# A decoder trunk on one core: the embedding's gate panels loaded once and kept, and the first gathered tile's embedding placed ahead of the dense tiles'

**Profile.** One profiled execution on the slowest core, in us unless ns is written; L12 is line 12 of the kernel. 1 busy time (PEld: TensorE's weight loads), 2 busy tenths in 40 slices (PEclk: granted clock), 3 DMA queues, 4 the chain that ended last, 5 costly groups with the idle time before them and its releaser, 6 DMA issues. The chain is left out here.

```text
span 4200.5 us, 42966 instructions
## 1 busy us (share of the span) xinstructions
PE 3749.1 (89%) x15498; PEld 2773.6 (66%) x15498; DVE 2620.8 (62%) x5356; ACT 805.7 (19%) x1631; POOL 1874.8 (45%) x1714
## 2 busy tenths in 40 slices
PE   8889998978999999994797899989789999999937
PEld 7546787867666666651685467878676666666516
DVE  4765215747677676877657652167476777768776
ACT  2243302225000000000222433022240000000002
POOL 6101103775555555556471020047654554545563
PEclk9889999999999999997898999999899999999968
DMA  3201134548999999999722011445589999999997
GB/s 104 110 31 41 57 140 114 127 119 292 410 409 406 409 405 410 407 404 391 281 83 111 31 41 67 140 121 121 141 291 409 410 409 406 409 409 407 405 382 273
DMA packets 333955, 1063.93 MB, mean 253 GB/s; under 512 B 79152, under 2 KB 96176, under 8 KB 312496
## 3 DMA queue, kind: packets, MB, share of 16 engines
q0 software_dynamic: 184320, 537.08, 34.8%
q1 hardware_dynamic: 132368, 505.22, 31.8%
q10 hardware_dynamic: 17056, 18.88, 1.3%
HBM read 1025.27 MB, written 35.78 MB: 253 GB/s over the span
## 5 line engine op out<-in xcount | busy, mean ns | idle before, releaser
L1665 PE MATMUL bank<-v_tile,shared 128*128 128x512 f32 x2048 | 908.5, 598 | 40.6 <-DVE shared L2045 38.3
L2104 POOL DMA_INDIRECT u_rows<-in_peer_u,idx_all x512 | 653.8, 1277 | 592.6 <-DVE act_u L2003 476.8
L2015 DVE SCALAR_TENSOR_TENSOR x<-v_rows,act_w,x 128x1024 f32<-128x1024 f32 x512 | 657.7, 1285 | 345.0 <-DMA v_rows<-in_peer_v,idx_all 327.1
L2104 POOL DMA_INDIRECT v_rows<-in_peer_v,idx_all x512 | 570.3, 1114 | 412.9 <-DVE x L2015 319.6
L2003 DVE CUSTOM_DVE_ANT_0 u_rows<-u_rows,h 128x1024 f32<-128x1024 f32 x512 | 610.6, 1222 | 186.7 <-DMA u_rows<-in_peer_u,idx_all 184.0
L1665 PEld LDWEIGHTS bank<-v_tile,shared 128*128 128x128 f32 x2048 | 393.2, 192 | 494.5 <-issue 444.3
L2114 POOL DMA_INDIRECT first_cells<-first_gate,cell_all x256 | 414.5, 1619 | 579.8 <-DVEq L1995 466.8
L1653 PE MATMUL bank<-hT,bT 128*128 128x256 f32 x2048 | 454.3, 381 | 0.0
L1653 PEld LDWEIGHTS bank<-hT,bT 128*128 128x128 f32 x2048 | 390.8, 191 | 71.5 <-issue 21.9
L1557 PE MATMUL bank<-hT,ring 128*128 128x256 f32 x1536 | 341.0, 384 | 14.2 <-PEq L150 14.2
L1557 PEld LDWEIGHTS bank<-hT,ring 128*128 128x128 f32 x1536 | 294.4, 193 | 55.7 <-issue 15.8
(11 more groups left out here) (377 smaller groups left out, 4810.6 us busy)
## 6 DMA issues: line engine op xcount, KB each, us to landing
v_tile<-in_peer_v SPq DMA_DIRECT2D x256, 512.0 KB, 7.5
ring<-in_w_in_panels SPq DMA_DIRECT2D x76, 1024.0 KB
bT<-in_peer_ut SPq DMA_DIRECT2D x128, 512.0 KB, 8.0
ring<-in_peer_w_query SPq DMA_DIRECT2D x32, 1024.0 KB
aT<-in_peer_ut SPq DMA_DIRECT2D x64, 512.0 KB, 6.9
sT<-in_peer_ut SPq DMA_DIRECT2D x64, 512.0 KB, 6.8
ring<-in_ple_w_gate SPq DMA_DIRECT2D x24, 1024.0 KB
first_cells<-zeros SPq DMA_DIRECT2D x16, 1024.0 KB, 11.1
```

What stands on the lines that cost most here:

```text
L1665: ins = mm(acc[t][part][:, :], act_pair[p % AHEAD][:, at:at + P], v_tile[:, e % DENSE, part * 512:part * 512 + 512], start=(e == 0), stop= ...
L2015: stt(out=m.x[:, 2 + t, :], in0=vr[:, n % RINGS, :], scalar=act_w[:, p % 4, i:i + 1], in1=m.x[:, 2 + t, :], op0=ALU.mult, op1=ALU.add).the ...
L2104: nc.gpsimd.indirect_dma_start(out=rows[:, n % RINGS, :], out_offset=None, in_=table, in_offset=bass.IndirectOffsetOnAxis(ap=idx_all[:, t, ...
```

**Starting point.**

| what | value |
|---|---|
| median time, three runs | 4205.92 us |
| profiled execution, its own time | 4202.63 us |
| its span | 4200.5 us |
| TensorE busy (matmuls) | 3749.1 us, 89% |
| VectorE busy | 2620.8 us, 62% |
| GpSimd busy (issues the gathers) | 1874.8 us, 45% |
| ScalarE busy | 805.7 us, 19% |
| moved from and to memory | 1063.93 MB, mean 253 GB/s |
| loads of panels of ple_w_gate | 24, 1024.0 KB each |

**Task.**

```python
def peer_ffn(xf, w_query, keys1, keys2, expert_u, expert_v):   # 16384 experts
    ...
        top_s, pos = lax.top_k(cand_s, PEER_TOPK)               # 8 heads x 16 experts per token
        idx = jnp.take_along_axis(cand_i, pos, axis=-1)
        gate = jax.nn.softmax(top_s.astype(jnp.float32), axis=-1).astype(xt.dtype)
        act = jax.nn.gelu(jnp.einsum('td,thkd->thk', xt, expert_u[idx]))
        return jnp.einsum('thk,thkd->td', gate * act, expert_v[idx])

def hybrid_layer(x, pe, ...):
    ...                                                         # mixers, output projection
    hf = rms_norm(x, norm_ffn).reshape(b * seq, d)
    x = x + peer_ffn(hf, peer_w_query, peer_keys1, peer_keys2, peer_u, peer_v).reshape(b, seq, d)
    x = x + jax.nn.sigmoid(rms_norm(x, ple_norm) @ ple_w_gate) * (pe @ ple_w)
    return x
```

**Change tried.** Unit 1 (tile 2) goes ahead of unit 0: its norm begins after chunk 57, two chunks ahead of unit 0's, whose place stays after chunk 59. Unit 1 gets buffers of its own (its normalized tile in `h`, its transpose and its sigmoids in the idle `scores`, its statistics in other columns of `small`). The first three gate panels are loaded into the ring once and stay; the fourth is loaded once, in two halves of 0.5 MB, into `bT` and the queries' buffer. All these loads, and those of the gain, p and ple_w, are issued at the place of chunk 54. A layer loads 4 MB of ple_w_gate instead of 12 MB.

```diff
@@ -1346,6 +1346,7 @@
 CELL_OCT = OCT * P
 LATE_CHUNKS = 4
 DENSE_END = 59
+LOADS_AT = 54
 
 
 def tail_order():
@@ -1403,16 +1404,14 @@
         if p - pairs in CHUNKS_BESIDE:
             order += chunk(begun)
             begun += 1
-    after = {DENSE_END: [("add",), ("embed", 0)], DENSE_END + 1: [("scale", 0), ("turn", 0)], DENSE_END + 2: [("turned", 0)]}
-    for unit in range(2):
-        at = DENSE_END + 2 + 2 * unit
-        if unit:
-            after.setdefault(at - 2, []).append(("embed", unit))
-            after.setdefault(at - 1, []).extend([("scale", unit), ("turn", unit)])
-            after.setdefault(at, []).append(("turned", unit))
+    after = {LOADS_AT: [("load_ple",)]}
+    for unit, at in ((1, DENSE_END - 2), (0, DENSE_END)):
+        after.setdefault(at, []).extend([("add",), ("embed", unit)] if unit == 0 else [("embed", unit)])
+        after.setdefault(at + 1, []).extend([("scale", unit), ("turn", unit)])
+        after.setdefault(at + 2, []).append(("turned", unit))
         for n in range(4):
-            after.setdefault(at + n // 2, []).append(("embedded", unit, n))
-            after.setdefault(at + n // 2 + 1, []).append(("embedding", unit, n))
+            after[at + 2 + n // 2].append(("embedded", unit, n))
+            after.setdefault(at + 3 + n // 2, []).append(("embedding", unit, n))
     done = 0
     for c in range(begun, CHUNKS + LAG):
         goal = min(PAIRS_ALL, -(-(c - begun + 1) * PAIRS_ALL // (DENSE_END - begun)))
@@ -1445,7 +1444,7 @@
         s = semaphores(m, COMMON + " wg_in keys_in gain_in p_in comb_ready rms_ready h_ready topped exp_done selected u_free v_free "
                        "first_chosen gelu_done out_free ple_rms ple_h ple_added slots_turned slots_here left_ready left_scaled right_ready hot_filled hot_read "
                        "stored0 stored1 pre_in0 pre_in1 pre_in2 pre_in3 v_in0 v_in1 v_in2 v_in3 gate_in0 gate_in1 "
-                       "pre_done pre_read gated v_done dense_added last_sums last_scaled")
+                       "pre_done pre_read gated v_done dense_added w_in last_sums last_scaled")
         sb = lambda n, shape, dt=F32: ctx.enter_context(nc.sbuf_tensor(f"{n}_{layer}", shape, dt))
         u = sb("u_rows", [P, RINGS, D])
         vr = sb("v_rows", [P, RINGS, D])
@@ -1488,6 +1487,15 @@
         ple_sig = shared[:, 0:4, :]
         ple_h = flat[:, 2 * D:4 * D].rearrange("p (t d) -> p t d", t=2)
         ple_hT = comb
+        idle = scores[:, :, :, :, :].rearrange("p a t s k -> p (a t s k)")
+        early_hT = idle[:, 0:D].rearrange("p (k n) -> p k n", k=KD)
+        early_sig = idle[:, D:2 * D].rearrange("p (n c) -> p n c", c=PANEL)
+        w_last = [a.rearrange("p a n -> p (a n)").rearrange("p (k c) -> p k c", c=PANEL) for a in (m.bT[:, 2:4, :], qry[:, :, :])]
+        ple_rank = {2: 1, 0: 2, 1: 3, 3: 4}
+        normed_of = lambda unit, t: h[:, 0, :] if unit == 1 else ple_h[:, t, :]
+        turned_of = lambda unit, t: early_hT if unit == 1 else ple_hT[:, :, t * P:(t + 1) * P]
+        sig_of = lambda unit, n: early_sig[:, n, :] if unit == 1 else ple_sig[:, n, unit_at(unit)[0] * PANEL:(unit_at(unit)[-1] + 1) * PANEL]
+        stat = lambda unit, t, k: small[:, 25 + k:26 + k] if unit == 1 else small[:, 18 + 2 * k + t:19 + 2 * k + t]
         act_pair = [shared[:, k, :] for k in range(AHEAD)]
         left = [a.rearrange("p (t n) -> p t n", t=4) for a in (gain[:, 0:512], gain[:, 512:1024], shared[:, 6, :], shared[:, 7, :])]
         right = [shared[:, 8 + k, :].rearrange("p (t n) -> p t n", t=4) for k in range(4)]
@@ -1520,7 +1528,7 @@
                 sources.append((io.w_out[layer, what[2]], KD, PANEL))
             if what[0] == "query":
                 sources.append((io.peer_w_query[layer, what[2]], KD, PANEL))
-            if what[0] == "embedded":
+            if what[0] == "embedded" and what[1] == 1 and what[2] < RING:
                 sources.append((io.ple_w_gate[layer, what[2]], KD, PANEL))
         panels = Panels(m, s, sources, early=RING)
         gate_count, out_count, turned_count, query_count, score_count, ple_count, sig_count = ({} for _ in range(7))
@@ -1667,15 +1675,15 @@
                     ins.then_inc(s.v_done, 1)
 
             def turn(unit):
-                if unit == 0:
+                if unit == 1:
                     pe.wait_ge(s.pre_read, PAIRS_ALL)
                 for t, tile in zip(unit_at(unit), UNITS[unit]):
-                    pe.wait_ge(s.ple_h, tile + 1)
+                    pe.wait_ge(s.ple_h, ple_rank[tile])
                     for part, banks in ((0, to_act), (1, to_vec)):
                         bank = banks.open()
                         for k in range(4):
                             kk = 4 * part + k
-                            ins = nc.tensor.transpose(bank[:, k * P:(k + 1) * P], ple_h[:, t, kk * P:(kk + 1) * P], m.c("ident"))
+                            ins = nc.tensor.transpose(bank[:, k * P:(k + 1) * P], normed_of(unit, t)[:, kk * P:(kk + 1) * P], m.c("ident"))
                         ins.then_inc(banks.filled, 1)
                 ple_count[unit] = to_act.n, to_vec.n
 
@@ -1687,18 +1695,23 @@
                         ins = mm(late_sum(n), pT[:, k, tile * P:(tile + 1) * P], w_ple[k][:, n * PANEL:(n + 1) * PANEL], start=(k == 0), stop=(k == 1))
                 ins.then_inc(s.last_sums, 1)
 
+            w_gate = {}
+
             def embedded(unit, n):
                 if n == 0:
                     pe.wait_ge(s.p_in, 16 * 4)
                     pe.wait_ge(s.act_read, ple_count[unit][0])
                     pe.wait_ge(s.vec_read, ple_count[unit][1])
-                w = panel()
+                if unit == 1 and n < RING:
+                    w_gate[n] = panel()
+                if unit == 1 and n == RING:
+                    pe.wait_ge(s.w_in, 16 * 2)
+                w = lambda k: w_gate[n][:, k, :] if n < RING else w_last[k // 4][:, k % 4, :]
                 bank = to_act.open()
                 for t in unit_at(unit):
                     for k in range(KD):
-                        ins = mm(bank[:, cols(t)], ple_hT[:, k, t * P:(t + 1) * P], w[:, k, :], start=(k == 0), stop=(k == KD - 1))
+                        ins = mm(bank[:, cols(t)], turned_of(unit, t)[:, k, :], w(k), start=(k == 0), stop=(k == KD - 1))
                 ins.then_inc(s.act_filled, 1)
-                panels.released.append((s.act_filled, to_act.n))
                 if unit == 2:
                     return
                 bank = to_vec.open()
@@ -1752,17 +1765,22 @@
                         sp.wait_ge(s.v_done, e - DENSE + 1)
                     sp.dma_start(v_tile[:, e % DENSE, :], io.peer_v[layer, e * P:(e + 1) * P, :]).then_inc(v_in[e % DENSE], 16)
 
-            def add():
+            def load_ple():
+                for _ in range(RING):
+                    panel()
                 sp.wait_ge(s.hot_filled, QUADS)
                 sp.dma_start(gain[:, :], io.ple_norm[bass.ds(layer, 1), :].partition_broadcast(P).rearrange("p l d -> p (l d)")).then_inc(s.p_in, 16)
                 sp.wait_ge(s.pre_done, KEYS)
                 sp.dma_start(pT, weight(io.p, layer, 0, 2, 0, T)).then_inc(s.p_in, 16)
                 for k in range(2):
                     sp.dma_start(w_ple[k], io.ple_w[layer, k * P:(k + 1) * P, :]).then_inc(s.p_in, 16)
+                sp.wait_ge(s.selected, PEER_HEADS)
+                for k in range(2):
+                    sp.dma_start(w_last[k], io.ple_w_gate[layer, RING][:, 4 * k:4 * k + 4, :]).then_inc(s.w_in, 16)
 
             loads = iter(range(len(sources)))
-            parts = {"gate": panel, "mix": panel, "out": panel, "query": panel, "embedded": panel, "pre": pre, "first_gates": first_gates,
-                     "values": values, "add": add}
+            parts = {"gate": panel, "mix": panel, "out": panel, "query": panel, "pre": pre, "first_gates": first_gates,
+                     "values": values, "load_ple": load_ple}
             for what, *n in order:
                 if what in parts:
                     parts[what](*n)
@@ -1856,24 +1874,24 @@
                 else:
                     act.wait_ge(s.dense_added, 1)
                 for t, tile in zip(unit_at(unit), UNITS[unit]):
-                    squares = h[:, 0, :] if unit == 2 else ple_h[:, t, :]
-                    step.step(f(squares, m.x[:, tile, :], ACT.Square, accum_out=pss[:, t:t + 1]))
-                    f(prms[:, t:t + 1], pss[:, t:t + 1], ACT.Sqrt, bias=m.c("eps"), scale=1.0 / D).then_inc(s.ple_rms, 1)
+                    squares = h[:, 0, :] if unit == 2 else normed_of(unit, t)
+                    step.step(f(squares, m.x[:, tile, :], ACT.Square, accum_out=stat(unit, t, 0)))
+                    f(stat(unit, t, 1), stat(unit, t, 0), ACT.Sqrt, bias=m.c("eps"), scale=1.0 / D).then_inc(s.ple_rms, 1)
 
             def turn(unit):
                 for t in unit_at(unit):
                     bank = banks.take()
```

(22 more changed lines are left out.)

**Effect.** The kernel needs nearly the same time, 0.26% more.

The changed kernel takes 4216.03 us (median of 10 runs, 4212.07 to 4221.0), the kernel before 4204.59 us beside it (10 runs, 4203.6 to 4206.87). The ratio is 1.0026, with a 95% interval of 1.0018 to 1.0035: 11.4 us slower, though it moves 16.8 MB less.

A forecast was written before the change was run, and what follows sets the result against it. VectorE's in-order work was taken to bound each layer's end, its idle time before the last unit being layer time. Terms summed to 7.9 us off and 7.9 us on per layer: no change, 4205 us, range 4193 to 4216 us.

The forecast's parts named there:

- The way to slower that I had named: End of each layer: chunk-54 loads hold up gathered rows, VectorE's new waits add up; 5 us a layer, 4216 us; slower 0.16.
- The loads were moved to an earlier place at no price: Loads issued at chunk 54: the sum charged only the fourth panel's 1 MB, 2.4 us; hold-up of gathered rows was left out.
- The extra 1 MB, 2.4 us a layer: Fourth gate panel, loaded while transfers run at 409 GB/s: adds 2.4 us a layer.
- The slow clock at the last unit, 3 us: Last unit of each layer: TensorE idles some 11 us ahead of it and its clock falls, adding an estimated 3 us.
- Two microseconds saved at the last unit: Last unit: its transposes no longer stand behind other TensorE work and a panel, saving about 2 us.
- Two microseconds of the 7.8 us wait for u rows would be absorbed: Chunks waiting for u rows: 5.5 us of unit 1's VectorE work moves among them, removing an estimated 2 us of wait.
- Unit 1's waits: VectorE in unit 1: waits of 2.6 us for one panel and an estimated 1.3 us for the others go away.
- New waits of 2.5 us a layer: VectorE near the layer's end: about 2.5 us for unit 0's transposes and fourth sum, and v rows in the last two chunks.
- Unit 0's longest wait: VectorE in unit 0: its 7.2 us wait stays, because its place and its 34 us of TensorE work stay.
- The saved 8 MB a layer bring nothing: Saved loads were issued mostly after 4124 us, where VectorE waited for TensorE and not for rows; 8 MB a layer.

**Why the prediction was wrong.**

The forecast was no change, 4205 us; the measured time is 4216.03 us against 4204.59 us, 0.26% slower, just above the upper end of the range of 4193 to 4216 us. The way to slower that I had named (loads at chunk 54 hold up gathered rows, and new waits of VectorE add up) was a true one, and I had given it too little weight.

The main cause of the measured outcome is a pair of costs that the change brings to the end of each layer. First, the loads of weights are issued ahead of the last eight tiles of expert rows, while transfers run at 410 GB/s: with the loads moved behind those tiles the kernel took 4212.38 us, 6.4 us above the kernel before instead of 11.4. Second, TensorE stands idle for 11.3 us ahead of the last tile's embedding and begins it at half clock: with TensorE kept at work there the kernel took 4212.45 us, 6.5 us above. With both, 4206.23 us, 2.3 us above. So undoing the pair takes off about 9 of the 11.4 us.

The traces divide the end of a layer by VectorE's work: from the 52nd to the 56th chunk of gathered rows, from there to the last unit (the embedding of the last tile), and the last unit. Step by step:

- **The loads were moved to an earlier place at no price: this step failed.** The sum charged only the extra 1 MB, 2.4 us a layer, and left the placement to the slower way. With the loads moved back and nothing else changed the kernel was 5.0 us faster, and 4.2 us faster when TensorE was kept at work in both. In the changed kernel the stage from chunk 52 to 56 moved 28.14 and 27.87 MB in the two layers, against 25.69 and 26.13 MB before, and grew from 62.6 and 64.9 us to 68.6 and 68.1 us. The stage behind it gave part of that back: with the loads late, both layers together were 5.5 us shorter up to chunk 56 and then 1.8 us longer. By both stages up to the last unit placement is worth 2.6 us a layer in the new order: the two kernels with early loads averaged 190.8 us there, the two with late loads 188.2 us. Of these 2.6 us only 0.9 us are waits for rows. The other 1.6 us are waits for TensorE at the embedding of tiles 0 and 1, whose first 32 products took 9.1 to 9.9 us in the four traced layers with early loads and 7.1 us, at full clock, in three of the four with late loads. In the old order of the units placement was worth 0.9 us a layer. That late loads cost less is measured; that they are the reason for the sooner clock is not shown (with the panels loaded again and the other loads late the same products took 9.9 and 9.4 us). The Trainium skill, page "DMA: Bandwidth & Descriptors", section "Issuing engines are not separate DMA queues", says that transfers started by SyncE and GpSimd run on the same 16 DMA engines and interleave; the trace agrees, with weights from SyncE and rows from GpSimd sharing 410 GB/s. Which single row waited for which load was not resolved.
- **The extra 1 MB, 2.4 us a layer: about right in size, but not isolated.** With panels kept, the old order and late loads the kernel took 4210.85 us, 7.0 us above before, and its traced layers were 2.8 and 2.9 us longer ahead of the last unit, 1.6 us of it in waits for rows.
- **The slow clock at the last unit, 3 us: right in kind and nearly in size.** The last unit took 22.0 and 21.8 us with the clock at 0.50 for its first part and 19.3 us with it at 1.00, so 2.7 us a layer. On the clock gate the Trainium skill says, in "TensorE: Matmul & The Clock Gate", section "What's actually happening", that the throttled clock is the default and activity releases it; the trace agrees, at 0.50 after 11.3 us of idleness and at 1.00 when sums were repeated in that gap.
- **Two microseconds saved at the last unit: this term was too large.** I took the transposes' wait behind other TensorE work and a panel's wait for a gain of 2 us. At full clock the last unit shortened from 19.9 to 19.3 us, 0.6 us.
- **Two microseconds of the 7.8 us wait for u rows would be absorbed: this term failed.** Those 7.8 us were read in a window from 4038 us, but the change's work moved to chunks after 4050 us, and from there on only 1.6 us of that wait remained in layer two. The waits for rows from chunk 52 to the last unit did not fall but rose, from 47.6 to 53.5 us over both layers.
- **Unit 1's waits (unit 1 is the embedding of tile 2), 3.9 us a layer, go away: right.** They were 3.7 us in each layer (2.62 and 1.1 us) and are gone.
- **New waits of 2.5 us a layer: too small.** For TensorE alone they were about 2.4 us in layer two and 4.5 us in layer one: 1.0 us for unit 0's transposes, 1.6 us more at its last sum (2.77 to 4.38 us), and in layer one 1.8 us at its first sum, where there had been none. Waits for v rows at the last chunks added about 1 us. So all waits for TensorE's embedding work went only from 28.7 to 28.1 us over both layers. Unit 0's longest wait, 7.2 us, stayed as forecast.
- **The saved 8 MB a layer bring nothing: no run contradicts it.** With the panels kept, the old order and late loads nothing was gained (7.0 us above before). But with the new order, panels loaded again for each unit and the other loads late the kernel took 4218.77 us, 6.4 us more than with the panels kept: there the same loads fall among the gathers.

VectorE's waits account for the loss: 5.9 us more for rows, 0.6 us less for TensorE and 4.0 us more in the last unit make 9.3 us over both layers, which is what the stages grew by, of the 11.4 us. For one layer the forecast had the time ahead of the last unit 1.0 us shorter (2.4 and 2.5 us in, 3.9 and 2 us off) and the last unit 1 us longer; measured were 2.7 us and 2.0 us longer.

**What to carry to other kernels.**

Bytes saved are worth what the limit of their moment says: 16.8 MB less brought no gain here, and the megabytes moved ahead by 41 us into the stage at 410 GB/s cost 4 to 5 us over the two layers. Before moving a load earlier, ask whether it crosses from a stage in which transfers have room into one in which they are the limit, and add up the waits over the whole stretch, since a later stage can give part of the time back. And when work is taken from in front of the last dependent step, look at what kept TensorE's clock up: an idle gap of 11.3 us there cost 2.7 us a layer, which repeated products, their results unchanged, gave back.

**What the runs showed of the hardware.**

Repeating the sixteen matmuls of the sums three times more, 10.4 us of work, in an idle gap held the granted clock at 1.00 in three of four traced layers, over pauses around the last transposes; in the fourth it fell to 0.65 over 4 us. Where it held, the first 48 of the last tile's 64 gate products took 10.60 us, where they took 12.65 us in the changed kernel. After pauses of about 8 us and the same twelve transposes, 32 equal products took 7.14 us in one execution and 9.15 us in another, as the clock rose sooner or later. The time of the changed kernel scatters more than the one before (4212.07 to 4221.0 us against 4203.6 to 4206.87 us beside it, though 28 runs of the kernel before in another comparison reached from 4201.63 to 4209.43 us); so do the old order with early loads (4210.03 to 4219.24 us) and the new order with late loads (4207.47 to 4217.09 us), while the old order with late loads stayed within 4209.42 to 4211.41 us. The cause of the scatter is not shown.
